# Two blocks of a fused four-layer network: the first loads and turns reordered, and the hgrn stage's decays and cumulative sums made in another way

### What is the reference?

```python
def even_mixer(x, w_in, ...):
    a_qk, a_v, a_o, a_g, b_q, b_k, b_v = split_cols(x @ w_in, ...)      # first product of the kernel
...
def hgrn2(q, f_logit, inp, g, lb, norm_g):          # per head; the kernel uses chunks of 128
    log_f = jnp.log(lb + (1.0 - lb) * jax.nn.sigmoid(z))
    k = (1.0 - lb) * jax.nn.sigmoid(-z)
    def step(state, chunk):
        b = jnp.cumsum(lt, axis=2)
        o_inter = jnp.einsum('bhtk,bhkv->bhtv', qt * jnp.exp(b), state)
        rel = b[:, :, :, None, :] - b[:, :, None, :, :]
        decay = jnp.exp(jnp.where(causal, rel, -jnp.inf))
        scores = jnp.einsum('bhtk,bhtsk,bhsk->bhts', qt, decay, kt)
        o = o_inter + jnp.einsum('bhts,bhsv->bhtv', scores, vt)
        ...
def forgetting_attention(q, k, v, f_logit, b_f):
    c = jnp.cumsum(jax.nn.log_sigmoid(f_logit + b_f), axis=1)            # one row per head
    logits = q @ k * scale + c[query] - c[key]                           # then causal softmax, times v
```

### Which lines change?

At the start: ScalarE runs a copy of one number, which loads its function table, as soon as a constant is set; it no longer waits for panel 0 before it issues the loads of x tiles 2 and 3, which go to SyncE's queue behind panel 1; the first turns go to banks 4 to 7; and the 16 high-by-high matmuls of the first panel wait only for `xT_hi` and `whi`, with the low products after them. In hgrn: the eight spreading matmuls and their copies are gone; the sums are written to DRAM and read back into `f_c1` and `f_c0` by two transfers that replicate them over the partitions, both issued by ScalarE. The decays of level 7 and `NL + 1` beyond the first twelve have no differences on POOL; the exponential takes the reference value as its bias, in 4 pieces (`NL + 1`) or 8 pieces (level 7). The first twelve exponentials come after job 5 (the Silu of g) and not after job 3 (the logarithms).

```diff
+            tok = slice(256 * half, 256 * half + 256)
+            at_start = used[0] == 0
+            if at_start:
+                pe.wait_ge(panel_hi_act, 2)
+                pe.wait_ge(hi_ready, n_turn["pe"])
+                for c in range(2):
+                    for k in range(KD):
+                        sl = slice(256 * k + 128 * c, 256 * k + 128 * c + 128)
+                        pe.matmul(PS[:, 2 * parts[0][0] + c, tok], whi[0][:, sl], xT_hi[:, k, tok], start=k == 0, stop=False,
+                                  skip_group_check=True)
             pe.wait_ge(lo_ready, n_turn["pe"])
...
+                        if at_start and i == 0:
+                            m = low_products(pe, o, w, x, k == KD - 1)
+                        else:
+                            m = product(pe, o, w, x, k == 0, k == KD - 1)
...
+            by_bias = {x for x in EX[PRE:] if x[1] in (NL + 1, 7)}
+            turn_d = [x for x in EX[PRE:] if x[1] != NL and x not in by_bias]
+            minus_ref = lambda h, c: scol[:, 44 + 4 * h + c:45 + 4 * h + c]
...
                 def logarithms(j):
+                    if j is jobs[5]:
+                        first_decays()
                     if j is not jobs[3]:
                         return
...
+                    act.wait_ge(G["f_sums"], 1)
+                    act.dma_start(sums_dram, f_rows[0:8, :]).then_inc(G["f_out"], 16)
+
+                def first_decays():
                     for h, l in EX[:PRE]:
...
-                def broadcast(k):
-                    act.wait_ge(G["f_bc"], k + 1)
-                    act.activation(f_c(spread(k)), PS[:, k % 2, :], ACT.Copy).then_inc(G["f_bc_read"], 1)
+                def broadcast(dst, h):
+                    act.dma_start(dst[:, :, :], sums_dram[h:h + 4, :].partition_broadcast(P)).then_inc(G["f_in"], 16)
...
                 turned_keys(0)
+                act.wait_ge(G["f_out"], 16)
+                broadcast(f_c1, 4)
                 for h, l in EX[PRE:]:
...
+                    if (h, l) in by_bias:
+                        m_ = P if l > NL else P // 2
+                        for c in range(NT):
+                            o = 128 * c
+                            m = act.activation(d[:, o:o + m_], b[:, o:o + m_], ACT.Exp, scale=-1.0, bias=b[:, o + m_ - 1:o + m_])
+                            if m_ < P:
+                                m = act.activation(d[:, o + m_:o + P], b[:, o + m_:o + P], ACT.Exp, bias=minus_ref(h, c))
...
-                    elif l == 3:
-                        broadcast(2 * (h - 1))
...
-                        broadcast(2 * (h - 1) + 1)
...
+                    elif l == 4 and h == 3:
+                        act.wait_ge(G["g_sc"], 2 * NL)
+                        broadcast(f_c0, 0)
                 put_out(2)
-                broadcast(6)
-                broadcast(7)
...
                 def stat(u):
+                    if u == 0:
+                        dve.wait_ge(G["f_in"], 32)
...
-                def broadcast(k):
-                    if k == 0:
-                        pe.wait_ge(evac_act, jobs[10].done[1])
-                    if k >= 2:
-                        pe.wait_ge(G["f_bc_read"], k - 1)
-                    h = spread(k)
-                    pe.matmul(PS[:, k % 2, :], ident[:, h:h + 1].to_broadcast([P, P]), f_rows[:, :], start=True, stop=True,
-                              skip_group_check=True).then_inc(G["f_bc"], 1)
...
-                    broadcast(2 * h)
...
-                    broadcast(2 * h + 1)
...
                 sp.dma_start(raw[n % NB][:, :].rearrange("p (k c) -> p k c", k=nk), src).then_inc(panel_loaded[n % NB], 16)
+                if n == 1:
+                    for t in (2, 3):
+                        sp.dma_start(x_row[:, t, :], a["x"][128 * t:128 * t + 128, :]).then_inc(x_loaded[t], 16)
...
-            act.wait_ge(panel_loaded[0], 16)
-            for t in (2, 3):
-                act.dma_start(x_row[:, t, :], a["x"][128 * t:128 * t + 128, :]).then_inc(x_loaded[t], 16)
-            act_turn(act, xT_hi, 0, KD, 0, 0)
+            act.wait_ge(one_set, 1)
+            act.activation(scol[0:1, 63:64], one_col[0:1, 0:1], ACT.Copy)
+            act_turn(act, xT_hi, 0, KD, 4, 0)
             act_cut(act, 0)
-            act_turn(act, xT_hi, 0, KD, 2, 1)
+            act_turn(act, xT_hi, 0, KD, 6, 1)
```

More of the change, by code:

```diff
@@ L278, in build @@
         panel_split = sem("panel_split")
-        first_lo = sem("first_lo")
+        first_lo, one_set = sem("first_lo"), sem("one_set")
         panel_used = sem("panel_used")
@@ L534, in build, with low_products @@
         held = []
+        def low_products(pe, o, lhs, rhs, stop):
+            pe.matmul(o, lhs[0], rhs[1], start=False, stop=False, skip_group_check=True)
+            return pe.matmul(o, lhs[1], rhs[0], start=False, stop=stop, skip_group_check=True)
         def pe_split(pe, jobs, half, turns=None):
@@ L540, in pe_split @@
                 parts = [(jobs[0].slot[0], proj_ready), (jobs[1].slot[0], proj_ready)]
+            tok = slice(256 * half, 256 * half + 256)
[8 more added lines that the diff above has]
+                                  skip_group_check=True)
             pe.wait_ge(lo_ready, n_turn["pe"])
-            tok = slice(256 * half, 256 * half + 256)
             for i, (slot, done) in enumerate(parts):
@@ L552, in pe_split @@
                         sl = slice(256 * k + 128 * c, 256 * k + 128 * c + 128)
-                        m = product(pe, PS[:, 2 * slot + c, tok], (h[:, sl], lo[:, sl]), (xT_hi[:, k, tok], xT_lo[:, k, tok]),
-                                    k == 0, k == KD - 1)
+                        o, w, x = PS[:, 2 * slot + c, tok], (h[:, sl], lo[:, sl]), (xT_hi[:, k, tok], xT_lo[:, k, tok])
+                        if at_start and i == 0:
+                            m = low_products(pe, o, w, x, k == KD - 1)
+                        else:
+                            m = product(pe, o, w, x, k == 0, k == KD - 1)
                 if half == 1:
@@ L1673, in stage_hgrn @@
             A.together = 2
-            names = ["f_cut", "f_sum", "f_read", "f_abs", "f_ln", "f_bc", "f_bc_read",
+            names = ["f_cut", "f_sum", "f_read", "f_abs", "f_ln", "f_sums", "f_out", "f_in",
                      "lb_in", "lb_exp", "lb_done", "g_lf", "g_scan", "g_din", "g_exp", "g_ops", "g_sc", "g_msk", "g_cpy",
@@ L1700, in decay_of @@
                 return kept_of[h, l] if (h, l) in kept_of else g_e[:, at_ex[h, l] % 2, :]
-            turn_d = [x for x in EX[PRE:] if x[1] != NL]
-            n_din = {x: n + 1 for n, x in enumerate(x for x in EX if x[1] != NL)}
+            by_bias = {x for x in EX[PRE:] if x[1] in (NL + 1, 7)}
+            turn_d = [x for x in EX[PRE:] if x[1] != NL and x not in by_bias]
+            n_din = {x: n + 1 for n, x in enumerate(x for x in EX if x[1] != NL and x not in by_bias)}
+            minus_ref = lambda h, c: scol[:, 44 + 4 * h + c:45 + 4 * h + c]
             def differences(eng, h, l, d):
@@ L1715, in differences @@
                 m.then_inc(G["g_din"], 1)
-            spread = lambda k: (k + 4) % 8
+            sums_dram = nc.dram_tensor("fox_sums", (8, S), F32).ap()
             f_c = lambda h: (f_c0 if h < 4 else f_c1)[:, h % 4, :]
@@ L1806, in act @@
                         act.wait_ge(G["g_ops"], i - 1)
-                    if l == NL:
-                        src = g_b[:, h, :]
+                    b = g_b[:, h, :]
+                    if (h, l) in by_bias:
[5 more added lines that the diff above has]
+                                m = act.activation(d[:, o + m_:o + P], b[:, o + m_:o + P], ACT.Exp, bias=minus_ref(h, c))
+                    elif l == NL:
+                        m = act.activation(d, b, ACT.Exp)
                     else:
                         act.wait_ge(G["g_din"], n_din[h, l])
-                        src = g_d2[:, turn_d.index((h, l)) % 2, :]
-                    act.activation(d, src, ACT.Exp).then_inc(G["g_exp"], 1)
+                        m = act.activation(d, g_d2[:, turn_d.index((h, l)) % 2, :], ACT.Exp)
+                    m.then_inc(G["g_exp"], 1)
                     if l == 2 and h >= 2:
                         put_out(h - 2)
-                    elif l == 3:
-                        broadcast(2 * (h - 1))
                     elif l == 5:
@@ L1857, in dve @@
                 step(dve.tensor_tensor(fr, f_min[0:8, :], f_abs[0:8, :], ALU.subtract))
-                step(dve.tensor_tensor_scan(fr, f_zero[0:8, :], fr, 0.0, ALU.add, ALU.subtract))
+                dve.tensor_tensor_scan(fr, f_zero[0:8, :], fr, 0.0, ALU.add, ALU.subtract).then_inc(G["f_sums"], 1)
                 lb = pcol("hgrn_lb").rearrange("p (r k) -> p r k", r=3)
@@ L1918, in dve @@
                 dve.wait_ge(evac_act, jobs[1].done[1])
+                step(dve.tensor_scalar(scol[:, 48:60].rearrange("p (h c) -> p h c", h=3), g_b[:, 1:4, 63:S:128], -1.0, None,
+                                       ALU.mult))
                 for i in range(PRE + 1):
```

(11 more changed lines are left out.)

### What did one profiled run look like?

One profiled execution on the slowest core, in us unless ns is written; L12 is line 12 of the kernel. 1 busy time (PEld: TensorE's weight loads), 2 busy tenths in 40 slices (PEclk: granted clock), 3 DMA queues, 4 the chain that ended last, 5 costly groups with the idle time before them and its releaser, 6 DMA issues.

```text
span 3001.1 us, 35505 instructions
## 1 busy us (share of the span) xinstructions
PE 2917.3 (97%) x14824; PEld 2436.3 (81%) x14824; DVE 915.2 (30%) x1424; ACT 745.8 (25%) x1492; POOL 1670.7 (56%) x1375
## 2 busy tenths in 40 slices
PE   8989999999999999999999999999999999999998
PEld 7877878888888768788888888788888887888887
DVE  3755204111025482041110334732110238521102
ACT  2236323101024363231110221542000233411001
POOL 5830572666656505726666567526666566066663
PEclk9999999999999999999999999999999998999999
DMA  4231331233223204213222332013222231032222
GB/s 143 95 136 48 125 114 56 99 99 99 98 85 119 71 15 139 99 57 106 93 97 98 103 102 88 11 37 110 94 97 99 98 106 57 31 111 98 98 98 84
DMA packets 184548, 271.21 MB, mean 90 GB/s; under 512 B 6708, under 2 KB 145972, under 8 KB 184388
## 3 DMA queue, kind: packets, MB, share of 16 engines
q1 hardware_dynamic: 174240, 243.28, 24.5%
q10 hardware_dynamic: 10148, 25.66, 2.5%
HBM read 266.79 MB, written 2.13 MB: 90 GB/s over the span
## 4 chain that ended last, share of the span: by engine, by line
PE 80%; DVE 8%; POOL 5%; DMA 4%; ACT 2%; issue 1%; ACTq 0%; DVEq 0%; POOLq 0%
PE PS L484 23%; PE PS L486 23%; PE PS L485 23%; POOL wlo L2361 4%; PE PS L852 3%; PE PS L573 2%; DVE a_qk L1269 1%; PE PS L838 1%; DVE nmx L1604 1%; PE PS L997 1%; DMA raw<-mem_wkv 1%; ACT whi L613 1%; PE PS L1455 1%; DMA raw<-ffn_w 1%; DVE s_c L2249 0%
## 5 line engine op out<-in xcount | busy, mean ns | idle before, releaser
L2361 POOL TENSOR_TENSOR wlo<-raw,whi 128x512 fp32r<-128x512 f32 x918 | 1197.4, 1337 | 538.0 <-ACT whi L613 538.0
L484 PE MATMUL PS<-xT_hi,whi 128*128 128x512 f32 (+1 forms) x2304 | 847.2, 368 | 18.0 <-POOL wlo L2361 9.4
L485 PE MATMUL PS<-xT_lo,whi 128*128 128x512 f32 (+1 forms) x2304 | 842.8, 366 | 0.0
L486 PE MATMUL PS<-xT_hi,wlo 128*128 128x512 f32 (+1 forms) x2304 | 842.7, 366 | 0.0
L2353 POOL TENSOR_SCALAR whi<-raw 128x1024 fp32r<-128x1024 f32 x384 | 417.1, 1105 | 657.4 <-DMA raw<-ffn_w 225.6
L484 PEld LDWEIGHTS PS<-xT_hi,whi 128*128 128x128 f32 x2304 | 435.3, 189 | 93.5 <-POOL wlo L2361 9.9
L485 PEld LDWEIGHTS PS<-xT_lo,whi 128*128 128x128 f32 x2304 | 435.3, 189 | 70.8 <-issue 1.0
L486 PEld LDWEIGHTS PS<-xT_hi,wlo 128*128 128x128 f32 x2304 | 435.3, 189 | 69.7
L1039 DVE TENSOR_TENSOR htmp<-sil,PS 128x512 f32<-128x512 f32 x88 | 56.5, 684 | 804.2 <-ACT sil L1024 804.2
L484 PE MATMUL PS<-whi,h_hi 128*128 128x512 f32 x704 | 274.8, 390 | 1.2 <-POOL wlo L2361 1.2
L486 PE MATMUL PS<-whi,h_lo 128*128 128x512 f32 x704 | 274.0, 389 | 0.0
(11 more groups left out here) (384 smaller groups left out, 3107.8 us busy)
## 6 DMA issues: line engine op xcount, KB each, us to landing
raw<-ffn_w SPq DMA_DIRECT2D x66, 1024.0 KB, 5.0
raw<-ffn_w_gu SPq DMA_DIRECT2D x44, 1024.0 KB, 5.1
raw<-ffn_w_down SPq DMA_DIRECT2D x22, 1024.0 KB, 4.9
raw<-mem_wkv SPq DMA_DIRECT2D x16, 1024.0 KB, 5.2
raw<-even_w_in SPq DMA_DIRECT2D x14, 1024.0 KB, 5.2
raw<-ev_w_in SPq DMA_DIRECT2D x14, 1024.0 KB, 5.3
raw<-odd_w_in SPq DMA_DIRECT2D x12, 1024.0 KB, 5.2
raw<-od_w_in SPq DMA_DIRECT2D x10, 1024.0 KB, 5.1
```

What stands on the lines that cost most here:

```text
L484: pe.matmul(o, lhs[0], rhs[0], start=start, stop=False, skip_group_check=True)
L485: pe.matmul(o, lhs[0], rhs[1], start=False, stop=False, skip_group_check=True)
L486: return pe.matmul(o, lhs[1], rhs[0], start=False, stop=stop, skip_group_check=True)
L2361: m = pool.tensor_tensor(wlo[b][:, cs], raw[b][:, cs], whi[b][:, cs].bitcast(F32), ALU.subtract)
```

### How long did it take before?

| | |
|---|---|
| median of 3 runs | 3006.47 us (3005.61 to 3013.05) |
| profiled execution | 3002.93 us, its span 3001.1 us |
| PE busy | 2917.3 us (97%) |
| PEld (weight loads) | 2436.3 us (81%) |
| POOL busy | 1670.7 us (56%) |
| DVE busy | 915.2 us (30%) |
| ACT busy | 745.8 us (25%) |
| chain that ended last | PE 80%, DVE 8%, POOL 5%, DMA 4%, ACT 2%, issue 1% |

### What was predicted before the run?

The prediction took TensorE to bound the kernel nearly everywhere, with gaps to win at the start and in hgrn. Its sum was 3006.5 - 3.8 (start) - 3.7 (hgrn: 2 and 1.7) = 2999.0 us, range 2994.5 to 3003.5 us.

### Did it help?

Run time stayed within half a per cent, down by 0.46%.

The changed kernel takes 2995.66 us (median of 5 runs, 2994.04 to 2999.58), the kernel before 3007.03 us beside it (5 runs, 3005.61 to 3013.05): 11.4 us less. The recorded ratio is 0.9954, 95% interval 0.9937 to 0.9970 (it is worked out from the single runs; the quotient of the two medians is 0.9962): faster, by more than 0.3% on either, though the interval's upper end lies just at 0.3%. The profiled execution took 2995.66 us, its span is 2993.9 us; that of before was 3001.1 us, so the two traces differ by only 7.2 us.

A forecast was written before the change was run, and what follows sets the result against it.

The forecast's parts named there:

- most of the chance on a change within 0.3%: Whole kernel: chance 0.63 for within 0.3%, 0.33 for faster by over 0.3%, 0.04 for slower by over 0.3%.
- Start, predicted 3.8 us: Kernel start: with the table loaded early, copies and cut run sooner and high products start some 3.8 us sooner.
- The low parts and panel 1 were in time, as predicted: Kernel start: 16 high matmuls cover the making of the low parts; panel 1 should land early enough.
- The tail of hgrn's loop, predicted 1.7 us: End of hgrn's loop: only the last two spreading pieces, 0.86 us each, lie on TensorE's chain; 1.7 us won.
- I count 2 us for all of this: hgrn's loop before the tail: fewer POOL differences, split exponentials and removed matmuls' delay of level 4 together win 2 us.
- that loss at up to 1 us a head: hgrn, level 7: eight small exponentials, perhaps 1.8 us for 0.63, on two buffers; up to 1 us for each of three heads.
- The way to the other side, 3010 us: hgrn and start: VectorE starved some 3 us a head while the early start waits for panel 1; 3010 us.
- The starving of VectorE: hgrn: split exponentials and the two replicating transfers issued on ScalarE starve VectorE by some 3 us a head.

### Why the prediction of 2999.0 us was too small a gain

The kernel became faster by 11.4 us (3007.0 to 2995.7 us, ratio 0.9954, 0.9937 to 0.9970); predicted were 7.5 us, 2999.0 us, with most of the chance on a change within 0.3%. The main cause of the gain is shown by stretches of the traces: TensorE is held up less at three places, by two waits and by two small matmuls. 3.95 us went at the start (first evacuation of a projection at 46.75 us, before at 50.70), 2.5 us in hgrn's projections (162.52 us for 165.04), and 1.8 us in hgrn's loop over decay levels (53.97 us for 55.81). That is 8.3 us. That the predicted 7.5 us come so near is luck: the sum had 2 us that did not come and lacked 2.5 us that did.

- **Start, predicted 3.8 us: right.** With ScalarE's table loaded early (at 2.31 us) and no wait for the first panel, the first copy ran at 10.26 us, and TensorE's first product began at 14.35 us, before at 18.03. With the high products put back behind the low parts the first evacuation came at 48.14 us: 1.4 us of the gain are the order of the products, 2.6 us ScalarE's earlier start. The split is good to about 1 us, as the first evacuation differs by 0.9 us between traces with the same start. The low parts and panel 1 were in time, as predicted, in the changed kernel; with the changes of the start alone TensorE waited 1.3 us for a low part of the weights, behind first products that ran faster (2.15 us for 3.48).
- **The tail of hgrn's loop, predicted 1.7 us: right within what the traces can tell.** Only the last two pairs of spreading matmuls, 0.86 us each, lay where TensorE set the end. With the bias form taken out and the transfers kept, the loop was 54.06 us against 55.81: 1.75 us; with the matmuls put back it was 56.42 us, and both pieces stood on the chain again. (The bias form is the exponential that takes its reference value as a bias, in pieces, with no difference made before it.) The loop of equal code differs by up to 0.8 us between traces, so the size is less sure than the place.
- **"I count 2 us for all of this" on VectorE's side of the loop: this step failed.** Half of it happened: with five differences off GpSimd, VectorE's multiplies of keys fell from 768 to 597 ns. The four groups of half-tile multiplies together went from 25.3 to 22.6 us. But the exponential of level 7 in eight pieces takes some 1.9 us, and VectorE waited 2.7 us in front of its multiplies for it. I had priced that loss at up to 1 us a head and still netted 2 us; the net is 0.1 us (53.97 us with, 54.06 us without the bias form), nothing that can be told from the differences between traces. With the sums spread by matmuls and copied by ScalarE again, VectorE waited 4.2 us for the pieces, and the loop took 56.42 us. In the kernel before VectorE was busy 11.89 of the 12 us from 1892 to 1904, in the changed one 11.06: a full engine gains from shorter operations only if the engine that feeds it, ScalarE here, keeps pace.
- **Missed: the twelve early exponentials moved behind the Silu.** I described the move and gave it no term. Before, ScalarE was still in that list when the Silu of g could have run (at about 1805 us, an estimate): nine exponentials and 15.2 us of waits for VectorE's differences lay ahead of it, it began at 1827.22 us, and TensorE waited 2.0 us for the bank that the Silu frees. With only this move undone the wait was back at 2.1 us, and the projections took 166.74 us for 162.52; 1.8 us of that went with a fall of the granted clock to 0.83. The list of TensorE's waits in the projections' stretch shows it with 2.0 us; the prediction read waits only from the loop on.
- **The rest of the 11.4 us.** By the stretches the gain is 8.3 us, 0.28%, which would still be within 0.3%. In ten more runs the changed kernel was 8.7 us ahead (2996.48 against 3005.17 us). Among executions with the same mean granted clock of TensorE the two lie 7.2 to 8.7 us apart, and 3.9 us where the changed kernel has only two. What is beyond that goes with the granted clock: the kernel before was at 0.990 or less in 20 of 56 executions, the changed one in 2 of 15, and all kernels with at least a part of the change in 11 of 75. What in the change would do that is open. Putting the spreading matmuls back left the clock at 0.9923, which does not speak for those. The prediction had no term for the clock; by the stretches alone, even with the missed 2.5 us, the change stays within 0.3%, where most of the chance lay.
- **The way to the other side, 3010 us, did not come about.** The starving of VectorE was real but was balanced, and no row shows a wait of ScalarE for the transfers of the sums.

The Trainium skill, page "SBUF — State Buffer", section "SBUF: two separate sides", says that VectorE with two SBUF inputs and a GpSimd operation that reads SBUF take a pair of ports from each other, whole instructions at a time. The traces agree: the multiply of 128x256 mostly takes 0.41 to 0.43 us or 0.83 to 0.84 us, with single ones at 0.73, 0.90 to 0.92 and 1.26 us. The mean of the group that writes `g_row` from the keys fell from 768 to 597 ns when GpSimd had 32 half differences to take in place of 38 and two whole ones, and was 767 ns with all the differences back on GpSimd.

### What carries over to other kernels?

An engine that runs its queue in order and waits inside a list of small operations delays whatever stands behind the list. Look at what a waiting engine has next in its queue, and put the operation that frees a bank for TensorE first (2.0 us here, for a move of one call). The longest wait need not be the one that costs: 28.90 us of waiting ended before the Silu could have run; nine exponentials with 15.2 us of shorter waits between them held it back. Splitting an operation to spare one engine pays only as far as the engine that takes the pieces has room; in a loop with two buffers and two busy engines it came out even. When the runs of one kernel spread by more than the change, compare stretches of the traces between instructions that did not change, and executions at a like granted clock, ahead of any medians. Take the same stretch from several traces of equal code first: the loop here differed by 0.8 us with nothing changed in it.

### What did the runs show that I had not expected?

- The granted clock falls at few places, where TensorE has gaps (around 190, 220, 380, 1200 and 2520 us; the changed kernel's TensorE was busy for 8.25 of the 10 us from 220). Not every trace shows every one of them, and how long the clock stays low differs from run to run. Read in stretches of 10 us, at 2510 to 2560 us it was at 0.50 to 0.54 for one to two stretches in all traces but one, where it was 0.67 to 0.75 for three; at 220 to 250 us it was anything from 0.83 in one stretch to 0.50 in two. The same kernel's spans were 2993.9 and 3006.6 us, and 10.4 of the 12.7 us between them arose ahead of the first layer norm, where the clock stood at 0.50 for 20 us more. The Trainium skill, page "TensorE: Matmul & The Clock Gate", section "HAM oscillation — how this bites in real kernels", describes a clock that falls after waits of TensorE and makes the work behind them run at half speed; the rows at 230 to 250 us (0.50, 81 matmuls in place of 154) agree.
- A wait of 2.1 us of TensorE for the Silu went with a fall of the granted clock to 0.83 in one trace, where the stretch took about 1.8 us more than the waits explain. With waits of 2.0 and 1.9 us for it, the kernel before and the one with the start alone changed showed no fall there. So a short wait can go with a loss of about its own length on top, but need not.
- The exponentials in the chain follow each other at 0.24 us when they are 64 columns wide, against 0.63 us for one of 512: eight pieces take about three times as long as one whole.
- Between logarithm and exponential ScalarE loaded a table each time, 1.28 us, in both kernels. The Trainium skill, page "ScalarE: Activation LUTs", section "Table sets: the hidden batching unit", names a set that holds both, with one load; here the changes from one to the other in hgrn show an ACT_TABLE_LOAD each (before, at 1743.98, 1746.02 and 1768.43 us), and the measurement decides for this kernel.
